# Second layer's modulation made in the peer selection stage, three gather and buffer settings of the expert stage changed

## What was changed

Three things change. The modulation of layer 1 leaves the output projection of layer 0 and is made in the selection stage of the first peer layer: TensorE makes one or two pieces ahead of each of the later blocks of hidden products, ScalarE issues the loads and copies the rows, and the pieces use the four weight buffers and the two PSUM banks that the queries have left. In the expert stage of both peer layers the blocks read back from HBM have five buffers and no longer seven. And an early block (n < late) counts 2.3 late ones instead of 3.0 when the gather pairs are dealt out, so that more of the pairs come behind the later blocks.

```diff
@@ -177,7 +177,7 @@
             dve.drain().then_inc(self.scaled, 1)
 
 
-def out_projection(nc, cst, w_out, yT, modT, tag, ada=None):
+def out_projection(nc, cst, w_out, yT, modT, tag):
 
     with nc.cleanup_on_exit(), ExitStack() as ctx:
         sem = lambda n: nc.alloc_semaphore(n + tag)
@@ -185,14 +185,6 @@
         ps = [ctx.enter_context(nc.psum_tensor(f"wo_ps{s}" + tag, [P, 2 * BANK], F32)) for s in range(2)]
         w_in = [sem(f"wo_in{s}") for s in range(4)]
         w_free, prod, psum_free = sem("wo_free"), sem("wo_prod"), sem("wo_psum_free")
-        mod = None
-        if ada:
-            sb = lambda n, s: ctx.enter_context(nc.sbuf_tensor(n + tag, s, F32))
-            adab, adab_sem = sb("wo_adab", [P, NMOD * KD, 2]), sem("wo_adab_in")
-            mod_ps = [ctx.enter_context(nc.psum_tensor(f"wo_mod_ps{i}" + tag, [P, BANK], F32)) for i in range(2)]
-            mod_cols = ctx.enter_context(nc.psum_tensor("wo_mod_cols" + tag, [P, NMOD * KD, 2], F32))
-            mod = Modulation(nc, cst, ada[0], adab, ada[2], [sb(f"wo_ada{i}", [P, KD, P])[:] for i in range(8)],
-                             [q[:] for q in mod_ps], sb("wo_rows", [P, 2, BANK]), mod_cols[:], 0, NMOD * KD, "_wo" + tag)
         block = ctx.enter_context(nc.Block())
 
         @block.sync
@@ -213,27 +205,9 @@
                         last = nc.tensor.matmul(ps[m % 2][:, col], wst[:, m % 4, k, :], yT[:, k, tok],
                                                 start=(k == 0), stop=(k == KD - 1))
                 last.then_inc(prod, 1)
-                while mod and mod.made < (m + 1) * mod.pieces // KD:
-                    mod.pe(pe)
-            if mod:
-                mod.pe_end(pe)
-
-        if mod:
-            @block.scalar
-            def _(act):
-                act.dma_start(adab[:], ada[1]).then_inc(adab_sem, 16)
-                while mod.loaded < len(mod.slots):
-                    mod.sp(act)
-                for g in range(mod.groups):
-                    mod.act(act, g)
-                    for _ in range(mod.GROUP):
-                        if mod.loaded < mod.pieces:
-                            mod.sp(act)
 
         @block.vector
         def _(dve):
-            if mod:
-                mod.clear(dve)
             for m in range(KD):
                 dve.wait_ge(prod, m + 1)
                 for c, (tok, col) in enumerate(segments()):
@@ -241,9 +215,6 @@
                                                           modT[:, 2 * KD + m, c:c + 1], cst.XT[:, m, tok],
                                                           op0=ALU.mult, op1=ALU.add)
                 last.then_inc(psum_free, 1)
-            if mod:
-                dve.wait_ge(adab_sem, 16)
-                mod.dve(dve)
 
 
 
@@ -1037,7 +1008,7 @@
     return due, begin + [span + 1.0]
 
 
-def peer_select(nc, cst, wqk, h_hi, h_lo, vals, idxs, pk, gather, eh, tiles, pairs, tag):
+def peer_select(nc, cst, wqk, h_hi, h_lo, vals, idxs, pk, gather, eh, tiles, pairs, tag, ada=None):
 
 
 
@@ -1079,14 +1050,25 @@
         taken = sem("sl_taken")
         split = sem("sl_split")
         eh.psH = [ctx.enter_context(nc.psum_tensor(f"sl_psH{s}" + tag, [P, BANK], F32)) for s in range(2)]
+        mod = None
+        if ada:
+            adab = sb("sl_adab", [P, NMOD * KD, 2])
+            adab_sem = sem("sl_adab_in")
+            mod_cols = ctx.enter_context(nc.psum_tensor("sl_mod_cols" + tag, [P, NMOD * KD, 2], F32))
+            mod = Modulation(nc, cst, ada[0], adab, ada[2], [w[:, 0:KD, :] for w in wst],
+                             [q[:] for q in psA], sb("sl_rows", [P, 2, BANK]), mod_cols[:], 0, NMOD * KD, "_sl" + tag)
         span, ex_at, row_at, pair_at, keys_at = select_times(pairs)
         due, begin = query_places(tiles, span, keys_at)
         passed = lambda times, m: sum(t < begin[m + 1] for t in times)
         queries = lambda m: range(due[m - 1] if m > 0 else 0, due[m])
+        m0 = due.index(NS) + 2
+        pieces = lambda m: 48 * min(max(m - m0, 0), tiles - 2 - m0) // (tiles - 2 - m0) if mod else 0
         block = ctx.enter_context(nc.Block(no_gpsimd_drain=True))
 
         @block.sync
         def _(sp):
+            if mod:
+                sp.dma_start(adab[:], ada[1]).then_inc(adab_sem, 16)
             for n in range(4):
                 sp.dma_start(wst[n][:], wqk[n]).then_inc(w_in[n], 16)
             for m in range(tiles):
@@ -1103,7 +1085,7 @@
 
         @block.scalar
         def _(act):
-            exps = moved = 0
+            exps = moved = groups = 0
             for m in range(tiles):
                 if m > 0:
                     eh.gelu(act, m - 1)
@@ -1119,6 +1101,13 @@
                     if n >= 2:
                         act.wait_ge(spr, n - 1)
                     nc.scalar.activation(qT[n % 2], psA[n % 2][:, 0:TD], ACT.Copy).then_inc(qcp, 1)
+                while mod and m >= m0 - 1 and mod.loaded < min(pieces(m - 1) + 4, mod.pieces):
+                    if mod.loaded == 0:
+                        act.wait_ge(spr, NS)
+                    mod.sp(act)
+                while mod and groups < pieces(m) // mod.GROUP:
+                    mod.act(act, groups)
+                    groups += 1
                 if exps < passed(ex_at, m):
                     exps += 1
                     act.wait_ge(ex_in, exps)
@@ -1136,6 +1125,12 @@
         def _(pe):
             turned = 0
             for m in range(tiles):
+                if mod:
+                    while mod.made < pieces(m):
+                        if mod.made == 0:
+                            pe.wait_ge(qcp, NS)
+                            pe.wait_ge(scp, NS)
+                        mod.pe(pe)
                 if turned < passed(row_at, m) - NG:
                     pe.wait_ge(rows, turned + 1)
                     pe.wait_ge(scp, NS)
@@ -1162,6 +1157,8 @@
                         last = nc.tensor.matmul(psB[n % 2][:, P * t:P * t + P], qT[n % 2][:, P * t:P * t + P],
                                                 wst[n % 4][:, KD, :], start=True, stop=True)
                     last.then_inc(spr, 1)
+            if mod:
+                mod.pe_end(pe)
 
         @block.vector
         def _(dve):
@@ -1170,6 +1167,8 @@
                 at = slice(P * j, P * j + P)
                 nc.vector.tensor_tensor(pk[:, 3, at], ps[j % 2][:, 2, :], pk[:, 2, at], ALU.subtract).then_inc(split, 1)
 
+            if mod:
+                mod.clear(dve)
             nc.vector.tensor_copy(places[:], cst.iota[:, 0:TK].unsqueeze(2).to_broadcast([P, TK, TK]))
 
             def first(t):
@@ -1266,6 +1265,9 @@
                     for _ in range(KEYS_PAIRS):
                         gather.pair(dve)
             low(ND - 1)
+            if mod:
+                dve.wait_ge(adab_sem, 16)
+                mod.dve(dve)
             dve.drain()
 
 
@@ -1393,15 +1395,14 @@
         first = eh.early
         vst = [sb(f"ex_vst{s}", [P, D]) for s in range(3)]
         gst = [sb(f"ex_gst{s}", [P, TD // TB, J, TB]) for s in range(2)]
-        est = [sb(f"ex_est{s}", [P, TD]) for s in range(5)] + eh.ge
-        NE = len(est)
+        est = [sb(f"ex_est{s}", [P, TD]) for s in range(5)]
         ge = [sb(f"ex_ge{s}", [P, TD]) for s in range(2)]
         gh = [sb(f"ex_gh{s}", [P, TD]) for s in range(3)]
         psH = ctx.enter_context(nc.psum_tensor("ex_psH" + tag, [P, 2, BANK], F32))
         psF = ctx.enter_context(nc.psum_tensor("ex_psF" + tag, [P, ND, 2, BANK], F32))
         v_in = [sem(f"ex_v_in{s}") for s in range(6)]
         g_in = [sem(f"ex_g_in{s}") for s in range(2)]
-        e_in = [sem(f"ex_e_in{s}") for s in range(NE)]
+        e_in = [sem(f"ex_e_in{s}") for s in range(5)]
         gelued, gated = sem("ex_gelued"), sem("ex_gated")
         added = sem("ex_added")
         copied, turned, summed = sem("ex_copied"), sem("ex_turned"), sem("ex_summed")
@@ -1412,7 +1413,7 @@
         gh_hi, gh_lo = ([f[:, TD * s:TD * s + TD] for s in range(3)] for f in flat)
         v_hi, v_lo = ([h[s].rearrange("p k e -> p (k e)") for s in range(3)] + [f[:, 3 * TD:3 * TD + D]]
                       for h, f in ((eh.u_hi, flat[0]), (eh.u_lo, flat[1])))
-        ends = [3.0 * min(n + 1, late) + max(0, n + 1 - late) for n in range(NK)]
+        ends = [2.3 * min(n + 1, late) + max(0, n + 1 - late) for n in range(NK)]
         begun = gather.paired
         calls = gather.PAIRS + 1 - begun
         paired = lambda n: min(calls, int(calls * ends[n] / ends[NK - 6]) + 1)
@@ -1440,16 +1441,16 @@
                 if n < late or n >= NK:
                     return
                 e = n - late
-                if e >= NE:
-                    sp.wait_ge(gated, n - NE + 1)
-                sp.dma_start(est[e % NE][:], hid[n]).then_inc(e_in[e % NE], 16)
+                if e >= 5:
+                    sp.wait_ge(gated, n - 4)
+                sp.dma_start(est[e % 5][:], hid[n]).then_inc(e_in[e % 5], 16)
 
             for n in range(4):
                 gate(n)
             for n in range(NK):
```

(15 more changed lines are left out.)

## What the kernel has to compute

```python
for i in range(DEPTH):
    mod_p = (cond_ctx @ ada_w[i] + ada_b[i]).reshape(1, N_MOD, 1, D_MODEL)
    mod_s = (cond_lat @ ada_w[i] + ada_b[i]).reshape(Bs, N_MOD, 1, D_MODEL)
    hp = _modulate(_rms_norm(xp, norm_w[i, 0]), mod_p[:, 0], mod_p[:, 1])
    ...
    yp, ys, ... = _rec_mixer(...) if i % N_MIXERS == 0 else _attn_mixer(...)
    xp = xp + mod_p[:, 2] * yp
    ...
    f = _peer(tokens, peer_w_q[i], peer_keys[i], peer_u[i], peer_v[i])
    ...
def _peer(x, w_q, sub_keys, u, v):
    q = (x @ w_q).reshape(T, PEER_HEADS, 2, PEER_DQ_HALF)
    s = jnp.einsum('thpd,hpnd->thpn', q, sub_keys)
    s1, i1 = lax.top_k(s[:, :, 0], PEER_TOPK)
    s2, i2 = lax.top_k(s[:, :, 1], PEER_TOPK)
    ...                                   # best 16 of the 256 sums: ids, gates
    hb = jax.nn.gelu(jnp.einsum('tkd,td->tk', u[ids], x), approximate=False)
    return jnp.einsum('tk,tkd->td', gates * hb, v[ids])
```

## Baseline

| what | value |
|---|---|
| time, median of 3 runs | 4261.34 us (4257.79 to 4263.39) |
| the profiled execution | 4257.79 us, span 4256.3 us |
| mean granted TensorE clock | 0.963 |
| PE (TensorE) busy | 3870.8 us, 91% |
| DVE (VectorE) busy | 3161.3 us, 74% |
| ACT (ScalarE) busy | 1165.2 us, 27% |
| POOL (GpSimd) busy | 637.3 us, 15% |
| all DMA traffic | 1118.37 MB, mean 263 GB/s |
| highest rate in one of 40 slices | 400 GB/s |
| gathered rows (queue q0) | 539.00 MB in 512 indirect transfers |
| modulation weights of one layer | 48 transfers of 512.0 KB |
| HBM reads of expert blocks back (ex_est, 192.0 KB) | median 17.1 us from issue to landing |

### Profiler output for the unedited kernel

One profiled execution on the slowest core, in us unless ns is written; L12 is line 12 of the kernel. 1 busy time (PEld: TensorE's weight loads), 2 busy tenths in 40 slices (PEclk: granted clock), 3 DMA queues, 4 the chain that ended last, 5 costly groups with the idle time before them and its releaser, 6 DMA issues. The chain is left out here.

```text
span 4256.3 us, 53856 instructions
## 1 busy us (share of the span) xinstructions
PE 3870.8 (91%) x18360; PEld 2263.7 (53%) x18430; DVE 3161.3 (74%) x6643; ACT 1165.2 (27%) x1923; POOL 637.3 (15%) x548
## 2 busy tenths in 40 slices
PE   7999978899999989989998877899989998998998
PEld 4667755665555545534444555566555554543444
DVE  1666640689989967778995676279998986779997
ACT  3111122211114421123332254111112441113333
POOL 0000000021222112221210000002122212222220
PEclk9999988899999999999998899999999999999999
DMA  4111165397899999999981000159889999999994
GB/s 161 48 45 46 48 232 191 128 353 298 339 374 344 382 349 384 381 374 398 381 312 49 30 1 20 69 191 360 302 350 354 377 370 364 378 373 380 398 400 179
DMA packets 295262, 1118.37 MB, mean 263 GB/s; under 512 B 31088, under 2 KB 130544, under 8 KB 226032
## 3 DMA queue, kind: packets, MB, share of 16 engines
q0 software_dynamic: 74752, 539.00, 32.2%
q1 hardware_dynamic: 145248, 328.82, 21.4%
q10 hardware_dynamic: 75024, 247.55, 15.1%
HBM read 1023.24 MB, written 92.01 MB: 262 GB/s over the span
## 5 line engine op out<-in xcount | busy, mean ns | idle before, releaser
L859 POOL DMA_INDIRECT room_p<-in_uv,ga_eidx_p x512 | 619.5, 1210 | 2951.6 <-DVEq L886 1927.1
L965 PE MATMUL sl_psH_p<-eh_spare_p,eh_ust_p 128*128 128x384 f32 x1920 | 638.0, 494 | 17.2 <-PEq L699 16.3
L885 DVE SCALAR_TENSOR_TENSOR ga_acc_p<-room_p,ga_ge_p,ga_acc_p 128x1024 f32<-128x1024 f32 x504 | 625.0, 1281 | 20.9 <-issue 0.9
L871 DVE CUSTOM_DVE_ANT_0 room_p<-room_p,hx_p 128x1024 f32<-128x1024 f32 x512 | 606.3, 1220 | 39.6 <-DMA room_p<-in_uv,ga_eidx_p 21.7
L965 PEld LDWEIGHTS sl_psH_p<-eh_spare_p,eh_ust_p 128*128 128x128 f32 x1920 | 370.2, 193 | 276.7 <-issue 30.9
L965 PE MATMUL gt_psH_p<-eh_spare_p,eh_ust_p 128*128 128x384 f32 x1152 | 489.6, 516 | 9.8 <-PEq L1047 5.2
L1474 PE MATMUL ex_psF_p<-eh_spare_p,h_hi_p 128*128 128x512 bf16 x1692 | 444.2, 383 | 47.4 <-DVE h_lo_p L1600 45.5
L1482 PE MATMUL ex_psF_p<-ex_vst_p,ex_gh_p 128*128 128x512 f32 x768 | 339.5, 592 | 2.7 <-DVE ex_gh_p L1588 2.7
L1474 PEld LDWEIGHTS ex_psF_p<-eh_spare_p,h_hi_p 128*128 128x128 bf16 x1728 | 168.6, 98 | 258.0 <-DVE eh_spare_p L1595 51.8
L410 PE MATMUL rec_psA<-rec_hT,rec_wst 128*128 128x128 f32 (+1 forms) x1024 | 292.0, 438 | 3.7 <-ACTq L150 2.8
L987 PE MATMUL ex_psH_p<-h_hi_p,eh_spare_p 128*128 128x384 bf16 x1024 | 262.8, 330 | 20.6 <-DVE eh_spare_p L952 20.6
(11 more groups left out here) (277 smaller groups left out, 5733.9 us busy)
## 6 DMA issues: line engine op xcount, KB each, us to landing
eh_ust_p<-in_uT SPq DMA_DIRECT2D x256, 512.0 KB, 8.3
ex_vst_p<-in_uv ACTq DMA_DIRECT2D x160, 512.0 KB, 8.4
gates<-gt_gs_p ACTq DMA_DIRECT2D x24, 2048.0 KB, 12.6
ex_gst_p<-gates SPq DMA_DIRECT2D x128, 384.0 KB, 15.0
eh_ust_p<-in_uv ACTq DMA_DIRECT2D x96, 512.0 KB, 8.8
hidden<-eh_ge_p ACTq DMA_DIRECT2D x192, 192.0 KB, 8.1
ex_est_p<-hidden SPq DMA_DIRECT2D x140, 192.0 KB, 17.1
rec_wst<-in_ada_w SPq DMA_DIRECT2D x48, 512.0 KB, 5.7
```

The costliest lines, as they stand in the source:

```text
L859: self.nc.gpsimd.indirect_dma_start(self.slot[s % self.RING], None, self.uv, bass.IndirectOffsetOnAxis(self.eidx[:, s:s + 1], 0)).then_inc ...
L871: nc.vector.tensor_tensor_reduce(out=row, in0=row, in1=self.hx[:, s // W, :], scale=1.0, scalar=0.0, op0=ALU.mult, op1=ALU.add, accum_out= ...
L885: nc.vector.scalar_tensor_tensor(acc[:], row, self.gw[:, s:s + 1], acc[:], op0=ALU.mult, op1=ALU.add)
L965: last = self.nc.tensor.matmul(self.psH[m % 2][:, 0:TD], self.ust[m % self.RAW][:, k, :], self.h_all[:, k, :], start=(k == 0), stop=(k == ...
```

## On the chip

New time over old: 1.0129, so slower.

The changed kernel takes 4313.61 us (median, 4306.96 to 4317.5) against 4259.77 us before: a ratio of 1.0129, with a 95% interval of 1.0115 to 1.0143. It is slower by about 54 us.

The account below looks back on a forecast made before the run. TensorE and the modulation-weight chain were to bind the projection, TensorE, VectorE and transfers the selection stage, TensorE the expert windows; 60 us less, 41 and 18 more gave about 1 us less, 4260 us, range 4230 to 4290.

Parts of the forecast that it names:

- The output projection gives back 60 us: Output projection of layer 0: without the modulation it falls from 133 us to layer 1's 73 us, 60 us less.
- The modulation costs the selection stage 41 us: Second part of the first selection stage: TensorE's work or the added bytes add 30 to 45 us, taken as 41.
- The sum: Whole kernel: 60 us less, 41 and 18 us more, about 1 us less, so no change at 4260 us.
- The moved pairs cost 10 us a layer, less 2 us gained early: Expert stages: about four gather pairs a layer move late; VectorE gets 20 us more, late window 10, early gains perhaps 2.
- The two buffers fewer cost 1 us a layer: Expert stages: five buffers cost 1 us a layer, since five blocks of 4.2 us cover a median landing of 17 us.
- The strongest way to slower: Late expert blocks: transfers and VectorE limit together, all 20 us a layer show, plus short prefetch: 4285 us; slower had 0.35.

## Looking back

### Why the prediction was wrong

The forecast was no change (4260 us, 4230 to 4290). The kernel became 54 us slower. The largest part of that is the four gather pairs a layer that moved behind the late expert blocks: with that number alone changed the kernel took 32 us more, because each pair takes VectorE 5 us where VectorE had no time to spare. The largest miss of the forecast is the modulation. It was to save 19 us (60 given back, 41 taken) and cost 11 us when moved alone: it gave 64 us back and took 77, because TensorE waited for its weights and then ran at the lower clock. The smaller buffers cost about 9 us. Point by point:

- **"The output projection gives back 60 us": right.** It went from 133 to 74 us, and the selection stage starts 63.6 us earlier, 1.8 us of which are from ahead of the projection.

- **"The modulation costs the selection stage 41 us": wrong, it cost 77.** This is the term that was mis-sized most. The sum took TensorE's work, or the bytes at 400 GB/s, whichever is longer, as if one of the two could be kept full; it named ScalarE's issuing behind its own waits, but gave it nothing beyond those two bounds. TensorE's own part was, if anything, sized high: with 44 of the 48 loads left out and all products kept, TensorE was busy for 39 us more than before (45 were forecast) and the stretch behind the queries took 266 us in place of 237, 29 more. With all loads it took 321 us (315 in the full change). So some 50 us, 55 by these two executions and 47 by the medians of the whole kernels, came from the loads alone. They are not a matter of bandwidth on the average: the stretch moved 346 GB/s before and 343 after, under the 400 that the sum had assumed. What the traces show is a short lead. Only four buffers take the weights in turn, and ScalarE issues a load when it has come past the gelu of the last block. From there until TensorE was ready for the piece 7 to 25 us passed, 12 in the median, and landing took 10.5 us in the median and up to 18: eleven of the twelve waits fell on leads under 14 us. ScalarE's timeline in the changed kernel (start, us, what) around one such load:

```profile
1140.11 0.33 ACTq L947 DMA_DIRECT2D hidden<-eh_ge_p  x1
1140.49 0.93 ACTq L76 DMA_DIRECT2D sl_wst_p<-in_ada_w  x2
...
1147.77 0.45 ACTq L76 DMA_DIRECT2D sl_wst_p<-in_ada_w  x1
```

and TensorE's timeline of the same kernel:

```profile
1140.48 5.43 PE L936 MATMUL sl_psH_p<-eh_spare_p,eh_ust_p 128*128 128x384 f32 x16
1148.12 0.62 PE L87 MATMUL sl_psA_p<-sl_wst_p,cond 128*2 128x128 f32 x16 [2.21 <-DMA sl_wst_p<-in_ada_w]
1155.03 1.03 PE L87 MATMUL sl_psA_p<-sl_wst_p,cond 128*2 128x128 f32 x16 [6.30 <-DMA sl_wst_p<-in_ada_w]
1156.00 1.87 PE L97 MATMUL sl_mod_cols_p<-pick,sl_rows_p 128*128 128x2 f32 x8
1157.72 8.13 PE L936 MATMUL sl_psH_p<-eh_spare_p,eh_ust_p 128*128 128x384 f32 x16
```

The weights of the product at 1155.03 were the first of the two loads issued from 1140.49 on. Around that time a piece took a median of 14.5 us to land, and TensorE was there after 8 us. The products stand in line ahead of the hidden block, so the block waits as well. The Trainium skill, in DMA: Bandwidth & Descriptors, section "Issuing engines are not separate DMA queues", says that transfers of all issuing engines run on the same 16 DMA engines and interleave; the trace agrees, as the windows of 1140 to 1157 us moved 418 to 424 GB/s with rows of experts, weights and stores in them.

- **The price of a wait was left out of that term.** Most waits of TensorE were followed by a stretch at the lower clock: the hidden block that takes 5.43 us took 8.13 us behind the wait above, where the windows show a granted clock of 0.59 in the wait and 0.65 in the block, and then 1.00 again. Behind the other waits, from 2.0 to 4.1 us, the next block took 6.0 to 7.1 us, behind two of 0.4 and 1.3 us its usual 5.43; the last wait, ahead of two blocks read as one, shows little. (The first windows row below is the wait, the second the block behind it, the third what follows.)

```profile
1148.00:1157.00 9.00, 2.58 (x37) 1.75 (x37) 7.75 (x14) 0.20 (x1) 1.93 (x2) 0.59 1.02 418
1157.00:1166.00 9.00, 9.00 (x29) 5.23 (x32) 7.38 (x12) 0.10 (x1) 0.00 (x0) 0.65 0.54 225
1166.00:1178.00 12.00, 12.00 (x80) 6.73 (x73) 5.02 (x7) 3.73 (x8) 2.84 (x2) 1.00 0.87 299
```

  With the same matmuls, TensorE was busy for 277 us at a clock of 0.91 with all loads and 258 us at 0.99 with four, where no hidden block took over 5.43 us. Of the 55 us between those two executions, 36 are idle time of TensorE and 19 are that slower clock. The Trainium skill's page TensorE: Matmul & The Clock Gate, section "Part 1: The HAM clock gate", gives a gate with two states, 1.2 and 2.4 GHz, set by how busy the array has been; the trace agrees, and 8.13 us for 5.43 is a block that ran partly at either level.

- **"The moved pairs cost 10 us a layer, less 2 us gained early", 16 us in both: wrong, 32 us with that number alone changed.** This is the other mis-sized term. The prediction had the right mechanism and VectorE's 20 us a layer, and then took half of them without a reason. Over the late window VectorE was busy for only 350 of 401 us, but none of the rest could take a pair. While pairs are due, in the first 340 us, VectorE is at work for 308 and waits for loads for 21, which leaves 11; the other 20 us lie behind the last pair, in the last 47:

```profile
2210.00:2257.00 47.00, 46.77 (x218) 21.65 (x220) 26.98 (x37) 14.64 (x21) 0.00 (x0) 1.00 0.17 54
```

  A window over both hides that. With the pairs alone moved, the late parts grew by 18 and 22 us, about VectorE's 20 us of added work each and not 10, and the early parts gave back 3 and 4 us, a little more than the 2 that were forecast.

- **Is it VectorE or the transfers?** Both were near their limit in the late part before: the transfers moved 387 GB/s while pairs were due, and the moved pairs bring 8.4 MB a layer as well, which is 22 us at that rate. With 89 of the 96 blocks read back left out, the late part of layer 0 fell from 403 to 380 us, as much as VectorE had waited for loads in it (21 us). The moved pairs then still cost 41 us, no less than the 32 beside full transfers, with VectorE busy for 96% of the window and the transfers at 358 GB/s. And with all loads kept, moving the pairs did not raise VectorE's waits for loads (21 us in the late part of layer 0 without, 18 with). So the pairs are paid for in VectorE's order of work, about 5 us each; loads that land late are a cost of their own, and it too is paid there.

- **"The two buffers fewer cost 1 us a layer": too low.** Alone they cost 2 to 12 us. The prediction set five blocks of 4.2 us, 21 us, against a median landing of 17 us. Beside that median stood landings of up to 38 us, with five buffers of up to 32, and a late one holds VectorE: with five buffers alone it waited 35 us for them in ten waits in the late part of layer 0. With seven it waited 1 us for them and 19 us for gates, so the net is 14 us there. In the full change it waited 17 us for them and not for gates, and the late part of layer 0 was no longer (421 us) than with the pairs alone moved: there the two costs did not add.

- **The sum** was -60, +41 and +18. The runs and traces gave -64, +77 (11 us more for the modulation alone, as timed), +32 and +9. The strongest way to slower that was named, all of the moved pairs' 20 us a layer, nearly came about, but it reached only to 4285 us, since the selection stage's loads were not in it.

What stays open: how much of the 50 us would go with more buffers, or with loads issued from a queue that does not stand behind the gelu. Neither was tried, and leaving the loads out takes away their bytes as well as their short lead, so the lead as the cause is read from the waits and not tested by itself. Open too is whether the loads of the late expert part land late for want of room on the DMA engines or because of the order in which they are issued.

### What to carry to other kernels

Moving work to a busy stage is priced by the wait that it adds there, not by the larger of its work and its bytes: compare the lead of each load (when it is issued, how long until its use) with the landing time in that stage, and add the slower clock behind such waits of TensorE. Spare time of an engine counts only in the stretch where the new work is due, and only what its waits for loads leave, so cut the window where the work ends before reading a busy share. For a prefetch depth look at the late landings and not only at their median. And when a wait for one load appears, look whether another at the same instruction has gone.

### What the runs showed of the hardware

Twelve waits of at most 6.3 us, 33 us in sum, stand in a 315 us stretch at a granted clock of 0.93, which was 0.96 before. Between the two kernels that differ in the weight loads alone, with thirteen such waits (37 us) and with none, it was 0.91 and 0.99, and the busy time of the same matmuls 277 and 258 us. A wait of 2.7 us was followed by a block of 7.1 us in place of 5.43. Loads of 512 KB had landed in a median of 5.6 us in the first modulation of the kernel, and in 10.5 us in the selection stage, beside gathers and expert weights. A pair of gather steps in the expert stage takes VectorE 5.4 us from its first operation to the next block's product.
